# Pairing turned batches and attention outputs between dense products in the mixer of a trunk layer

### What does this kernel compute?

```
h = LN0(x) * (1 + scale1) + shift1
x = LN1(alpha * x + gate1 * Mix(h))
h = LN0(x) * (1 + scale2) + shift2
x = LN2(alpha * x + gate2 * ECMoE(h))

Mix: qa,ka,va,ra,af,ab,qd,kd,vd,ga,gb = split(h @ w_in)
     o_a = rms_norm(GLA both directions) * silu(ra)
     s = q k^T * dh**-0.5 for the two halves c of each of 8 heads
     p = softmax(s); pd = p[0] - lam * p[1]; o_d = pd @ v     # differential attention
     o_d = rms_norm(o_d) * (1 - lam_init)
     out = (sigmoid(ga) * (o_a @ w_proj_a) + sigmoid(gb) * (o_d @ w_proj_b)) @ w_out
ECMoE: 16 SwiGLU experts (1024 x 2816 x 1024), each takes its top 16 context and 32 latent tokens
```

### Which lines change?

In the four batch stages two batches stand together ahead of two `k` of the job. In attention the job has three parts, of three, three and two `k`; both outputs of a round stand behind the first part, the first turned head behind the second and the second turned head behind the third, where it was. The outputs of the two items go side by side into bank 7 (256 columns). ScalarE copies both in one operation at the start of its round, ahead of all four exps, and squares each by itself. Behind the last round the same is done with `J_GB[0]`: both outputs and the first of the last two turned heads behind its first part, the second turned head behind its second part, the last two outputs behind its third. ScalarE's last joint copy stands behind two of the three gates.

```diff
--- before.py
+++ after.py
@@ -1134,14 +1134,16 @@
             pe.wait_ge(gla_msk, 3 * len(GLA_ITEMS))
             pe.wait_ge(gla_ocp, len(GLA_ITEMS))
             pe.wait_ge(rope_done, 8)
-            for h in range(AH):
-                batch([qd[:, t, h * P:(h + 1) * P] for t in range(T)])
-                job(J_VD[4], h, h + 1)
+            for h in range(0, AH, 2):
+                for g in (h, h + 1):
+                    batch([qd[:, t, g * P:(g + 1) * P] for t in range(T)])
+                job(J_VD[4], h, h + 2)
             pe.wait_ge(rope_done, 16)
             pe.wait_ge(ld_cache, 64)
-            for h in range(AH):
-                batch([kd[:, t, h * P:(h + 1) * P] for t in range(T)] + [kc[:, h * P:(h + 1) * P]])
-                job(J_VD[5], h, h + 1)
+            for h in range(0, AH, 2):
+                for g in (h, h + 1):
+                    batch([kd[:, t, g * P:(g + 1) * P] for t in range(T)] + [kc[:, g * P:(g + 1) * P]])
+                job(J_VD[5], h, h + 2)
             wait_family(pe, F_QT)
             wait_family(pe, F_KT)
 
@@ -1173,11 +1175,11 @@
             def att_out(i):
                 t, h = ATT_ITEMS[i]
                 pe.wait_ge(att_tcp, i + 1)
-                if i:
+                if i and i % 2 == 0:
                     pe.wait_ge(att_ocp, i)
                 vs = [vd[:, 0, :]] if t == 0 else [vd[:, 1, :], vd[:, 2, :], vc]
                 for n, v in enumerate(vs):
-                    x = pe.matmul(banks[:, 7, 0:P], ppT[i % 2][:, n * P:(n + 1) * P], v[:, h * P:(h + 1) * P],
+                    x = pe.matmul(banks[:, 7, i % 2 * P:(i % 2 + 1) * P], ppT[i % 2][:, n * P:(n + 1) * P], v[:, h * P:(h + 1) * P],
                                   start=(n == 0), stop=(n == len(vs) - 1))
                 x.then_inc(att_o, 1)
 
@@ -1187,26 +1189,36 @@
             for i in range(0, n, 2):
                 att_scores(i)
                 att_scores(i + 1)
-                for m in range(4):
-                    job(ATT_JOBS[i // 2], 2 * m, 2 * m + 2)
-                    if m < 2 and i >= 4:
-                        att_out(i - 4 + m)
-                    if m >= 2 and i >= 2:
-                        att_turn(i - 4 + m)
-            for m in range(4):
-                job(J_GB[0], 2 * m, 2 * m + 2)
-                att_out(n - 4 + m)
-                if m < 2:
-                    att_turn(n - 2 + m)
+                job(ATT_JOBS[i // 2], 0, 3)
+                if i >= 4:
+                    att_out(i - 4)
+                    att_out(i - 3)
+                job(ATT_JOBS[i // 2], 3, 6)
+                if i >= 2:
+                    att_turn(i - 2)
+                job(ATT_JOBS[i // 2], 6, KT)
+                if i >= 2:
+                    att_turn(i - 1)
+            job(J_GB[0], 0, 3)
+            att_out(n - 4)
+            att_out(n - 3)
+            att_turn(n - 2)
+            job(J_GB[0], 3, 6)
+            att_turn(n - 1)
+            job(J_GB[0], 6, KT)
+            att_out(n - 2)
+            att_out(n - 1)
             job(J_GB[1])
             pe.wait_ge(oa_g, T)
-            for k in range(KT):
-                batch([o_a[:, t, k * P:(k + 1) * P] for t in range(T)])
-                job(J_GB[2], k, k + 1)
+            for k in range(0, KT, 2):
+                for g in (k, k + 1):
+                    batch([o_a[:, t, g * P:(g + 1) * P] for t in range(T)])
+                job(J_GB[2], k, k + 2)
             pe.wait_ge(od_g, T)
-            for k in range(KT):
-                batch([o_d[:, t, k * P:(k + 1) * P] for t in range(T)])
-                job(J_GB[3], k, k + 1)
+            for k in range(0, KT, 2):
+                for g in (k, k + 1):
+                    batch([o_d[:, t, g * P:(g + 1) * P] for t in range(T)])
+                job(J_GB[3], k, k + 2)
             for j in J_GB[4:]:
                 job(j)
             for j in J_PA:
@@ -1724,19 +1736,20 @@
                 act.wait_ge(att_t, i + 1)
                 cp(ppT[i % 2][:, 0:nk * P], banks[:, 6, 0:nk * P]).then_inc(att_tcp, 1)
 
-            def out_copied(i):
+            def outs_copied(i):
 
                 t, h = ATT_ITEMS[i]
-                act.wait_ge(att_o, i + 1)
-                b = banks[:, 7, 0:P]
-                link(cp(o_d[:, t, h * P:(h + 1) * P], b))
-                act.activation(b, b, ACT.Square, accum_out=s("eb", i, i + 1)).then_inc(att_ocp, 1)
+                act.wait_ge(att_o, i + 2)
+                link(cp(o_d[:, t, h * P:(h + 2) * P], banks[:, 7, 0:2 * P]))
+                for m in range(2):
+                    b = banks[:, 7, m * P:(m + 1) * P]
+                    act.activation(b, b, ACT.Square, accum_out=s("eb", i + m, i + m + 1)).then_inc(att_ocp, 1)
 
             n = len(ATT_ITEMS)
             for i in range(0, n, 2):
+                if i >= 4:
+                    outs_copied(i - 4)
                 for m in range(2):
-                    if i >= 4:
-                        out_copied(i - 4 + m)
                     exps(i + m)
                 if i >= 2:
                     probs_copied(i - 2)
@@ -1745,12 +1758,12 @@
                     job_copy(ATT_JOBS[i // 2])
             for j in (J_RA[-1], J_RA[-2]):
                 wait_job_copied(act, j)
+            outs_copied(n - 4)
             for m in range(2):
-                out_copied(n - 4 + m)
                 probs_copied(n - 2 + m)
             for m in range(2):
                 gla_gate(m)
-                out_copied(n - 2 + m)
+            outs_copied(n - 2)
             gla_gate(2)
 
             act.wait_ge(att_ocp, n)
```

### Where does the old version spend its time?

How to read it: one execution, slowest core, us unless ns; L and a number is a source line. 1 busy time by engine, 2 the same in 40 slices (tenths; PEclk the granted TensorE clock), 3 DMA queues, 4 the chain that set the end, 5 groups by cost and what they waited for, 6 DMA issues and landing times.

```text
span 1784.3 us, 19113 instructions
## 1 busy us (share of the span) xinstructions
PE 1660.0 (93%) x7934; PEld 778.2 (44%) x7934; DVE 513.5 (29%) x978; ACT 300.3 (17%) x644; POOL 56.6 (3%) x91
## 2 busy tenths in 40 slices
PE   6999999999999999898988989898988989898997
PEld 4767777778863333332323232332323232333332
DVE  4575647765771111010101011010101011011041
ACT  2543354563331000000000000000000000000100
POOL 3110000021000000000000000000000000000000
PEclk9999999999999999999999999999999999999999
DMA  9962233237599999999999999999999999999997
GB/s 352 357 229 101 78 127 102 85 111 256 219 388 420 396 427 431 435 430 432 431 436 423 435 432 430 436 432 434 433 428 427 435 430 435 433 429 435 426 427 314
DMA packets 58527, 638.74 MB, mean 358 GB/s; under 512 B 5232, under 2 KB 5416, under 8 KB 36208
## 3 DMA queue, kind: packets, MB, share of 16 engines
q1 hardware_dynamic: 54736, 629.83, 84.3%
q0 software_dynamic: 3744, 8.26, 1.5%
HBM read 634.17 MB, written 3.90 MB: 358 GB/s over the span
## 4 chain that ended last, share of the span: by engine, by line
PE 59%; DMA 38%; ACT 1%; DVE 1%; issue 0%; SPq 0%; POOL 0%; POOLq 0%; ACTq 0%; DVEq 0%
PE banks L1395 25%; DMA ring<-in_w_exp_gate 19%; PE banks L969 18%; DMA ring<-in_w_exp_up 17%; PE banks L1530 3%; PE banks L1377 2%; PE banks L967 2%; DMA ring<-in_w_exp_down 2%; PE banks L920 1%; PE banks L1159 1%; PE banks L978 1%; PE banks L1180 1%; PE banks L965 1%; PE banks L1116 1%; PE banks L1090 1%
## 5 line engine op out<-in xcount | busy, mean ns | idle before, releaser
L1395 PE MATMUL banks<-ring,O 128*64 128x512 f32 (+1 forms) x2844 | 636.1, 598 | 75.5 <-DMA ring<-in_w_exp_gate 53.5
L1395 PEld LDWEIGHTS banks<-ring,O 128*64 128x64 f32 x2844 | 199.0, 139 | 515.3 <-issue 414.2
L1530 PE MATMUL banks<-ring,O 128*64 128x512 f32 x1400 | 304.6, 593 | 7.5 <-ACT O L1871 6.7
L2437 DVE TENSOR_TENSOR X<-X,banks 128x512 f32<-128x512 f32 x90 | 61.9, 688 | 612.5 <-PE banks L1377 612.5
L969 PE MATMUL banks<-slot_parts,X_parts 128*128 128x512 f32 x672 | 191.1, 405 | 0.0
L1530 PEld LDWEIGHTS banks<-ring,O 128*64 128x64 f32 x1400 | 101.6, 137 | 199.3 <-issue 193.5
L969 PEld LDWEIGHTS banks<-slot_parts,X_parts 128*128 128x128 f32 x672 | 119.8, 188 | 32.3 <-issue 10.7
L1866 ACT ACTIVATE O<-banks 128x512 f32<-128x512 f32 (+1 forms) x48 | 23.7, 563 | 645.2 <-PE banks L1395 645.2
L1995 DVE TENSOR_TENSOR slot_parts<-ring,slot_parts 128x512 fp32r<-128x512 f32 x168 | 106.2, 695 | 13.7 <-ACT slot_parts L1585 13.2
L969 PE MATMUL banks<-slot_parts,H_parts 128*128 128x512 f32 x384 | 106.9, 391 | 0.0
L1585 ACT ACTIVATE O<-banks 128x128 f32<-128x128 f32 (+3 forms) x51 | 22.4, 439 | 495.1 <-PE banks L1306 388.8
(11 more groups left out here) (348 smaller groups left out, 1176.4 us busy)
## 6 DMA issues: line engine op xcount, KB each, us to landing
ring<-in_w_exp_up SPq DMA_DIRECT2D x26, 5632.0 KB, 28.2
ring<-in_w_exp_down SPq DMA_DIRECT2D x26, 4096.0 KB, 24.9
ring<-in_w_exp_gate SPq DMA_DIRECT2D x13, 5632.0 KB, 27.6
ring<-in_w_exp_gate SPq DMA_DIRECT2D x13, 4224.0 KB, 26.3
ring<-in_w_exp_down SPq DMA_DIRECT2D x15, 3072.0 KB, 22.5
ring<-in_w_in SPq DMA_DIRECT2D x16, 2048.0 KB, 8.7
ring<-in_w_exp_up SPq DMA_DIRECT2D x8, 2816.0 KB, 23.1
N<-in_w_exp_gate SPq DMA_DIRECT2D x15, 1408.0 KB, 30.4
```

The source lines that it names most:

```text
L1395: x = pe.matmul(banks[64 * w:64 * w + 64, 3 * m + b, 0:(i1 - i0) * P], xeT[:, 2 * (k % 4) + k // 4, :], w4[:, w, i0 * P:i1 * P], start=(k ...
L1530: x = pe.matmul(banks[64 * w:64 * w + 64, (4 if last else 6) + dc, :], hidT[:, i, 64 * w:64 * w + 64], rows[:, w, dc * BANK:(dc + 1) * BAN ...
L2437: dve.tensor_tensor(dst, dst, banks[:, 3 + n % 3 if spread or last else 6 + n % 2, :], ALU.add).then_inc(acc_done, 1)
```

### What were the times without the change?

| | |
|---|---|
| median of three runs | 1785.69 us (1785.31 to 1785.84) |
| the profiled execution | 1786.09 us, span of its instructions 1784.3 us |
| TensorE clock granted | 0.979 over the span, 1.00 in every stretch from 226 to 509 us |
| TensorE busy | 1660.0 us (93%) |
| VectorE, ScalarE, GpSimd busy | 513.5, 300.3, 56.6 us |
| DMA | 638.74 MB, 358 GB/s over the span, 430 in the experts' part |
| 249 to 266 us (queries and keys turned) | TensorE busy 17.00 us of 17.00 |
| 266 to 365.5 us (attention rounds) | 98.72 of 99.50 |
| 365.5 to 380.6 us (behind attention) | 14.70 of 15.10 |
| 380.6 to 397.4 us (`o_a` and `o_d` turned) | 16.05 of 16.80 |

### What did the forecast say?

The chain of waits was taken as nearly all TensorE up to 714 us, expert weights' DMAs behind. Terms 0 + 1.6 + 0.75 + 0.4 made 2.8 us longer, so 1788.5 us; 8-in-10 range 1785.3 to 1791.0.

### Did it help?

Change in run time: +0.15%.

The changed kernel takes 1788.38 us (median of 20 runs, 1787.13 to 1790.17), the kernel before 1785.35 (20 runs beside it). The ratio is 1.0015, 95% interval 1.0009 to 1.0022: 3.0 us slower, against 2.8 forecast. The profiled execution has a span of 1786.6 us.

The account below looks back on a forecast made before the run.

Parts of the forecast that it names:

- Part 2: Attention rounds: TensorE waits for ScalarE's turned copy in the 8 rounds with 384-wide exps, 0.20 us each, 1.6 us lost.
- Part 3: End of attention: ScalarE's chain from the last turned head to the third `o_a` batch comes 0.75 us later.
- Part 4: `o_a` batches: GpSimd's scalings beside VectorE's subtractions delay an odd copy, so the sixth batch waits, 0.4 us lost.
- Part 1: Batch stages and attention outputs: fewer switches between small and dense products on TensorE gain 0; bounds 2.2 us gained, 0.5 lost.
- What lies behind moves one to one: Behind the mixer: a microsecond won or lost in it moves everything behind by the same, DMA included.
- A: Rival, attention rounds: ScalarE's wait is about 0.45 us, not 0.14, 5.5 us lost in all, 1791.2 us; chance 0.17.
- B: Rival, attention rounds: no wait, ScalarE's path 0.15 us shorter than summed, 1786.9 us in all; chance 0.22.
- C: Rival, TensorE's switches between kinds of product: each costs 0.08 us, 2.2 gained, 1784.2 to 1786.3 us; chance 0.08.

Follow-up runs that it names:

- e1: Only the four batch stages paired, attention as in the kernel before: 1786.28 us against 1785.17 for the kernel before, ratio 1.0004.
- e6: Changed kernel with exps ahead of the joint copy and ScalarE's and VectorE's work behind attention reordered: 1783.33 us against 1785.08 for the kernel before.
- e7: Kernel before, nothing paired, with the same new order of ScalarE's and VectorE's work behind attention as e6: 1784.71 us against 1785.08.
- e4: Changed kernel with `J_GB[0]` in parts of two, three and three tiles, last two turned heads earlier: 1787.39 us against 1785.17 for the kernel before.
- e5: Changed kernel with two of GpSimd's three `o_d` scalings cut to one column per head: 1787.62 us against 1785.08 for the kernel before.
- e3: Changed kernel with ScalarE's joint copy of the outputs behind the round's four exps: 1786.03 us against 1785.17 for the kernel before.

### Why was the prediction right?

The time is 1788.4 for 1788.5, and all three losses are where they were said to be. That the time agrees within 0.1 us is luck: the sizes are off in both directions, 0.4 too little in part 2 and 0.2 too much in parts 3 and 4, and the kernel before, timed again beside the change, came out 0.3 lower than the 1785.69 from which the forecast starts. What was forecast is a difference of 2.8 us, and 3.0 was measured.

- **Part 1, switches at 0: right.** Six transposes and six dense products take 2.05 us (250.93 to 252.98), two times 1.02 before. e1 excludes both the 0.08 for each and a loss of 0.02 each for the batches. For the outputs 0 was a little too low: the two rounds with outputs and 128 keys became 0.06 to 0.07 shorter each (7.08 to 7.01, 7.09 to 7.03), and e6 against e7 puts all rounds together at 0.19 gained.
- **Part 2, 1.6 forecast, 2.03 measured: right in its mechanism, one term mis-sized.** The sum for ScalarE's path said 4.06, and it took 4.15 (334.60, where the last output product starts, to 338.75). Every piece on ScalarE itself was right within 0.03 (the four exps 2.22 for 2.25, the turned copy 0.51 for 0.49). The term that failed is the last, "0.05 until TensorE sees it": it was 0.14 here (338.61 to 338.75). I had taken it from the wait at the third batch, where it is 0.05 again after the change (385.61 + 0.58 = 386.19, to 386.24). The trace before held a counter-example, the wait at the last output, which I read past: the square before it ends at 374.21, and TensorE starts at 374.36, 0.15 later. The two sums as written are 0.16 apart (4.06 - 3.90), though the text goes on with 0.14. TensorE's restart cost 0.03, half of what was said, and its nine dense products 2.14 where 2.16 was said. So 0.26 + 0.03 less 0.03 or so for the faster groups: the eight rounds are 0.24 to 0.27 longer each, 2.03 together.
- **Part 3, 0.75 forecast, 0.72 measured: right**, with both of its halves (6.43 to the copy, as worked out; 4.66 from there to the third gate for 4.68). e4 shows that this chain decides.
- **Part 4, 0.4 forecast, 0.27 measured: right in its mechanism**, the wait 0.20 and the slow restart 0.06, and e5 takes 0.23 of it away. The order of turns was not the one worked out: both subtractions were held up (1.75 and 2.39), one behind GpSimd's second scaling and one behind its third. The tiles are the second `gb` chunk's, not those of `w_pa` as I named them. That the two take turns is read from the trace: GpSimd's second scaling took 1.89, no longer than the first, though a subtraction had stood beside it for 1.2 us, and each of the two subtractions ends 0.55 behind the end of a scaling (385.42 to 385.97, 387.73 to 388.28). A shared bandwidth would have stretched the second scaling. The Trainium skill ("SBUF — State Buffer", section "SBUF: two separate sides") calls this an exclusive lock and not a bandwidth split, and the trace agrees. e5 shows that it is GpSimd's work which holds the subtractions up (0.69 at most without it), but does not tell a lock from shared bandwidth by itself.
- **What lies behind moves one to one: right.** From the third batch to the experts' first product it is 147.11 before and 147.38 after, and the 2.9 us of the mixer are the 3.0 of the runs.
- **Rivals.** A (ScalarE later by clearly more) is excluded by 0.26 against the 0.45 it needs; B (no wait in the rounds) by the timeline and e3; C (switches dear) by e1.

### What carries over to other kernels?

When operations are joined to save a fixed cost, work out when the joined one can start and what is queued behind it on its engine: here the copy was cheaper, but it stood ahead of four exps and started 1.3 us later in its round (5.18 us behind the first scores of the round, 329.73 to 334.91, in place of 3.85, 328.74 to 332.59). Where one engine is full, look first at the pauses of the engines that serve it, and put work which can be done at any time (a gate, a table load, a split) into them: with that and one moved statement the paired kernel goes from 3.0 us above the kernel before to 1.8 below it. A small change to a nearly full engine is read in distances between starts, counted from a common place in both traces: the timed runs told the whole 3.0 us from zero (interval 1.6 to 3.9), but not its parts of a few tenths.

### What did the runs show of the hardware?

- A group of dense products does not always take the same time, though nobody waits. The nine behind twelve outputs took 2.14 us to the next turn in all six such rounds of the changed kernel (334.63 to 336.77) and in two of e3's, and 2.16 in e3's other four (333.00 to 335.16). Six behind three transposes took 1.47. So the small products ahead do not settle it alone; the cause was not looked for.
- How long TensorE takes to go on after ScalarE's record ends differs by place and is steady at each: 0.14 us before the turns of all eight rounds, and 0.14 to 0.15 before the first scores and the last output in the kernel before, but 0.05 before the third batch and before the dense products at 383.21. The cause is open.
- VectorE's subtraction (both inputs in SBUF) and GpSimd's scaling take turns, a whole operation each: one subtraction took up to 2.39 us in place of 0.68, and GpSimd's third scaling, which had to wait for the first subtraction, 2.34 in place of 1.90.
